# Cores 2 and 3: one plain fp32 block for the queries and latent keys; cores 2 to 7: another order of products and weight splits in the first tiles of layer A's out-projection

## The diff under test

For cores 2 and 3 (`fused`: no sample tile, no shared tile, N >= 6) `project_own` and `prepare_latent` give way to one block, `own_queries`. Its weights are loaded whole and used as plain fp32 with one matmul each; `norm_b` is multiplied into the transposed x (`scale_own`), `norm_cq` into the transposed cq, and the norm of cq into the queries when they are read. The loads start when the last out-projection product is done (`y_done`). The cq weights, which core 3 loaded and split in tiles 2 to 5, no longer are.

```diff
@@ class Late
-        self.early_cq = N >= 7
-        self.split_cq = self.early_cq and not role.shared
+        self.plain = None
+class Plain:
+    def load(self, sp, dram, raw):
+        col = KVL + ROPE
+        for k in range(KC):
+            sp.dma_start(self.w[:, k, 0:QL], dram["w_b"][k * P:(k + 1) * P, col:col + QL]).then_inc(self.cq_loaded, 16)
+        sp.dma_start(self.gcq, dram["norm_cq"]).then_inc(self.uq_loaded, 16)
+        for k in range(3):
+            sp.dma_start(self.uq[:, k, :], dram["w_uq"][k * P:(k + 1) * P, :]).then_inc(self.uq_loaded, 16)
+        for u in range(2):
+            c0 = QL + 512 * u
+            for k in range(KC):
+                sp.dma_start(self.w[:, k, c0:c0 + 512], dram["w_b"][k * P:(k + 1) * P, col + c0:col + c0 + 512]).then_inc(self.g_loaded[u], 16)
...
@@ layer_a_heads, sync engine, behind the tiles
+                if plain:
+                    sp.wait_ge(y_done, 2 * N)
+                    plain.load(sp, dram, raw)
                 store_latents(N - 1)
@@ own_queries, tensor engine (new)
+            def latent_query(j):
+                if j == 0:
+                    pe.wait_ge(plain.cq_loaded, 16 * KC)
+                for k in range(KC):
+                    last = pe.matmul(ps[:, CQ[j], 0:QL], plain.y[:, k, rows(j)], plain.w[:, k, 0:QL], start=k == 0, stop=k == KC - 1)
...
+                for c in range(3):
+                    for k in range(3):
+                        last = pe.matmul(ps[:, c, :], cqT[:, k, rows(j)], plain.uq[:, k, c * 512:(c + 1) * 512], start=k == 0, stop=k == 2)
...
+                for k in part:
+                    last = pe.matmul(ps[:, 3, :], plain.y[:, k, rows(j)], plain.w[:, k, QL + 512 * u:QL + 512 * (u + 1)],
+                                     start=k == 0, stop=k == KC - 1)
...
+                    last = pe.matmul(ps[:, LAT[h // 2], h % 2 * KVL:(h % 2 + 1) * KVL], qnT[:, h, :], uk[:, h, :], start=True, stop=True)
...
+            for j in range(OWN):
+                latent_query(j)
+            for p in range(min(N, 4)):
+                turn_keys(p)
+            turn_cq(0)
+            for p in range(4, N):
+                turn_keys(p)
+            if OWN > 1:
+                turn_cq(1)
+            for j in range(OWN):
+                if j:
+                    gates(j, 0, range(KC))
+                queries_of(j)
+                if j == 0:
+                    gates(j, 0, range(KC))
+                else:
+                    gates(j, 1, range(0, 3))
+                turn_qn(j)
+                gates(j, 1, range(0, 4) if j == 0 else range(3, 5))
+                up(j)
+                turn_rotary(j)
+                gates(j, 1, range(4 if j == 0 else 5, KC))
+                turn_latents(j)
@@ build
-            prepare_latent(nc, dram, begin, ctx, role, whole, latents, cqT, (uv, *queries_up), (qlT, qrT), (ckvT, kr), ident, consts)
+            if fused:
+                own_queries(nc, dram, begin, ctx, spent, role, late.plain, pending, latents, (qlT, qrT), (ckvT, kr), gate, uv, whole, consts, ident)
```

```diff
@@ out_projection, tensor engine
+                    if fill and t == 1:
+                        out(t, 1, range(0, 4))
                     if t >= 1:
                         turn("x", t - 1, 0)
                         turn("x", t - 1, 1)
                     if lead:
                         between(t)
-                    out(t, 1, range(0, 4))
+                    if not (fill and t == 1):
+                        out(t, 1, range(0, 4))
@@ out_projection, scalar engine (the same on the vector engine)
+                    if t == 0:
+                        act.wait_ge(gains_loaded, 16)
+                        if fill:
+                            for n in late_items(0):
+                                split_item(n)
...
-                    for n in late_items(t):
+                    for n in after_tile(t):
                         split_item(n)
@@ out_projection, sync engine
-                    for n in late_items(t):
-                        load_item(n)
+                    if not (fill and t == 1):
+                        for n in late_items(t):
+                            load_item(n)
+                    if t == 0 and fill:
+                        for n in late_items(1):
+                            load_item(n)
```

More of the change, by code:

```diff
@@ L129, in __init__ @@
         self.cq_at = self.w_at + 2 * self.RAW
-        self.early_cq = N >= 7
-        self.words = max(2 * KC * N * P, self.cq_at + (KC * QL if self.early_cq else 0))
-        self.key_words = max(2 * N * P, KC * QL if self.early_cq else 0)
-        self.split_cq = self.early_cq and not role.shared
+        shared_cq = KC * QL if role.shared else 0
+        self.words = max(2 * KC * N * P, self.cq_at + shared_cq)
+        self.key_words = max(2 * N * P, shared_cq)
+        self.plain = None
     def place(self, full, store, keys, latents, kpe, gains):
@@ L146, in place, with __init__, hold @@
         self.dkv = by_row(self.w_at, KVL + ROPE), by_row(self.w_at + self.RAW, KVL + ROPE)
-        self.cq = (by_row(self.cq_at, QL), keys[:, 0:KC * QL].rearrange("p (k n) -> p k n", k=KC)) if self.split_cq else None
         self.gate = by_row(0, 384), by_row(self.w_at, 384)
+class Plain:
+    WIDE = 2 * 2 * KC * 512
+    def __init__(self, role, near, far, layer, asked):
+        OWN = len(role.own)
+        words = QL + D
+        self.y = near(layer, "own_y", [P, KC, OWN * P])
+        up = self.WIDE - KC * words
+        self.w = far(asked, "own_w", [P, KC, words], F32)
+        rest = far(asked, "own_w_uq", [P, up], F32)
+        self.uq = rest[:, 0:3 * HEADS * (P + ROPE)].rearrange("p (k n) -> p k n", k=3)
+        self.gcq = rest[:, 3 * HEADS * (P + ROPE):3 * HEADS * (P + ROPE) + 3]
+    def hold(self, kept):
+        self.cq_loaded, self.uq_loaded, self.uk_loaded = kept("own_cq_loaded"), kept("own_uq_loaded"), kept("own_uk_loaded")
+        self.g_loaded = [kept(f"own_g_loaded{u}") for u in range(2)]
+    def load(self, sp, dram, raw):
[9 more added lines that the diff above has]
+                sp.dma_start(self.w[:, k, c0:c0 + 512], dram["w_b"][k * P:(k + 1) * P, col + c0:col + c0 + 512]).then_inc(self.g_loaded[u], 16)
+            if u == 0:
+                for k in range(2):
+                    sp.dma_start(raw[:, 2 * k:2 * k + 2, :].rearrange("p a n -> p (a n)"),
+                                 dram["w_ukT"][:, k * 1024:(k + 1) * 1024]).then_inc(self.uk_loaded, 16)
 class Lead:
@@ L200, in layer_a_heads @@
     late = late_store
+    plain = late.plain if late else None
     fill = late is not None and N >= 6
@@ L294, in layer_a_heads @@
             dk_rope, kpe_ready, ckv_ready = sem("d_rope"), sem("d_kpe_ready"), sem("d_ckv_ready")
+        if plain:
+            own_scaled = sem("q_own_scaled")
+            plain.hold(kept)
         if lead:
@@ L379, in late_items, with after_tile @@
                 return range(FIRST + 2 * KC + 4 * t, FIRST + 2 * KC + 4 * t + 4)
[L380 to L383, removed]
+            return range(0)
+        def after_tile(t):
+            if fill and t < 2:
+                return late_items(1) if t == 0 else range(0)
+            return late_items(t)
         def target(n):
@@ L389, in target @@
                 return wh[:, h % 2, k, :], wl[:, h % 2, k, :], 512, ga[:, k:k + 1] if h < HEADS else None
-            high, low = late.dkv if h == HEADS + 2 else late.cq
-            return high[:, k, :], low[:, k, :], KVL + ROPE if h == HEADS + 2 else QL, late.gains[:, h - HEADS - 2, k:k + 1]
+            high, low = late.dkv
+            return high[:, k, :], low[:, k, :], KVL + ROPE, late.gains[:, 0, k:k + 1]
         def x1_count(t, parity):
@@ L430, in load_item @@
                     width = target(n)[2]
-                    col = 0 if h == HEADS + 2 else KVL + ROPE
-                    src = dram["w_b"][k * P:(k + 1) * P, col:col + width]
+                    src = dram["w_b"][k * P:(k + 1) * P, 0:width]
                 elif h >= HEADS:
@@ L1008, in last_tile @@
                 for p in range(3, N):
+                    if p == 5:
+                        act.wait_ge(own_used, len(BLOCKS))
+                        act.activation(lead.kept, bank_q[:, 0:2 * P], ACT.Tanh, scale=0.5).then_inc(g_tanh, 1)
                     keep_keys(p)
-                act.wait_ge(own_used, len(BLOCKS))
-                act.activation(lead.kept, bank_q[:, 0:2 * P], ACT.Tanh, scale=0.5).then_inc(g_tanh, 1)
             def out_projection():
@@ L1032, in out_projection @@
                                        accum_out=x_ssq[:, t, j:j + 1]).then_inc(x_squared, 1)
-                    if t == 0:
-                        act.wait_ge(gains_loaded, 16)
                     if lead and t >= 2:
@@ L1187, in lo, with scale_own @@
                     dve.tensor_tensor(lead.y[:, 4 * j:4 * j + 4, :], own, gain, ALU.mult).then_inc(own_scaled, 1)
+                if plain and kind == "x" and t in role.own_at and t < N - 1:
```

(62 more changed lines are left out.)

247 lines of the change are left out of this document (added).

## The program it belongs to

```python
# layer A: differential attention, then
x = x + o @ w_out_a                                    # out-projection, x: 1024 wide
kv_a = rmsnorm(x, norm_kv) @ w_dkv                     # 1024 -> 256 + 64, every frame
ckv  = rmsnorm(kv_a[..., :256], norm_ckv)
kpe  = rope(kv_a[..., 256:], pos)
# layer B: latent attention, own frames only
cq, g = split(rmsnorm(x, norm_b) @ w_in_b, [384])      # 1024 -> 384 + 1024
q = (rmsnorm(cq, norm_cq) @ w_uq).reshape(.., 8, 128 + 64)
q = concat([q[..., :128], rope(q[..., 128:], pos)])
o = mla(q, ckv, kpe)                                   # scores, softmax, values
x = x + (o * silu(g)) @ w_out_b
y = rmsnorm(x, norm_f)
```

## The kernel as it stood

| | us |
|---|---|
| three timed runs | 806.68, 803.75, 792.83 (median 803.75) |
| profiled execution, its own time | 794.86 |
| its span on the slowest core (core 3) | 792.6 |
| spans of cores 0, 1 | 635.4, 666.9 |
| spans of cores 2, 3 | 786.3, 792.6 |
| spans of cores 4 to 7 | 780.4, 772.1, 772.2, 776.2 |
| TensorE busy on core 3 | 715.1 (90%) |
| VectorE, ScalarE, GpSimd busy on core 3 | 462.6, 418.9, 224.8 |

### Profiler output for the unedited kernel

One profiled execution on the slowest core, in us unless ns is written; L12 is line 12 of the kernel. 1 busy time (PEld: TensorE's weight loads), 2 busy tenths in 40 slices (PEclk: granted clock), 3 DMA queues, 4 the chain that ended last, 5 costly groups with the idle time before them and its releaser, 6 DMA issues. The chain is left out here.

```text
span 792.6 us, 11640 instructions; the slowest of 8 cores (635.4 to 792.6 us)
## 1 busy us (share of the span) xinstructions
PE 715.1 (90%) x3682; PEld 599.8 (76%) x3682; DVE 462.6 (58%) x1134; ACT 418.9 (53%) x1192; POOL 224.8 (28%) x465
## 2 busy tenths in 40 slices
PE   3699999999999999999999997979999666789974
PEld 2478888888888888888888886858888655678863
DVE  3578767767677677677677677544333235633321
ACT  4577666656656656566566566442232136535430
POOL 0244444444444444344344343101111100000000
PEclk9899999999999999999999998999999777999998
DMA  6752112111111111111112122462420174600010
GB/s 201 211 180 64 41 34 67 38 40 61 37 52 50 37 50 54 36 50 54 50 35 66 39 65 85 125 194 77 127 63 1 62 241 134 253 1 1 1 54 29
DMA packets 49931, 60.57 MB, mean 76 GB/s; under 512 B 5696, under 2 KB 34112, under 8 KB 49856
## 3 DMA queue, kind: packets, MB, share of 16 engines
q1 hardware_dynamic: 49568, 59.16, 24.1%
q10 hardware_dynamic: 288, 0.52, 0.2%
HBM read 53.74 MB, written 5.93 MB: 75 GB/s over the span
## 5 line engine op out<-in xcount | busy, mean ns | idle before, releaser
L111 PE MATMUL core_a_pj<-core_wide_h,core_a_store 128*128 128x512 f32 x504 | 211.3, 419 | 12.8 <-DVE core_wide_l L1144 12.0
L113 PE MATMUL core_a_pj<-core_wide_h,core_a_store 128*128 128x512 f32 x504 | 201.3, 399 | 0.0
L112 PE MATMUL core_a_pj<-core_wide_l,core_a_store 128*128 128x512 f32 x504 | 200.8, 398 | 0.0
L111 PEld LDWEIGHTS core_a_pj<-core_wide_h,core_a_store 128*128 128x128 f32 x504 | 96.7, 192 | 30.9 <-DVE core_a_store L1154 13.5
L1070 ACT ACTIVATE core_a_p<-core_a_sc,core_a_nmax 128x128 f32<-128x128 f32 (+6 forms) x112 | 76.9, 688 | 72.5 <-DVE core_a_nmax L1313 69.1
L113 PEld LDWEIGHTS core_a_pj<-core_wide_h,core_a_store 128*128 128x128 f32 x504 | 96.2, 191 | 22.9
L112 PEld LDWEIGHTS core_a_pj<-core_wide_l,core_a_store 128*128 128x128 f32 x504 | 97.0, 192 | 17.6
L1420 POOL TENSOR_TENSOR core_a_roped<-core_a_xcos,core_a_xsin 128x128 f32<-128x128 f32 x112 | 76.2, 699 | 59.6 <-DVE core_a_xsin L1362 59.6
L1056 ACT ACTIVATE core_a_aT<-core_a_tr 128x512 f32<-128x512 f32 (+2 forms) x80 | 37.6, 470 | 80.8 <-PE core_a_tr L657 80.7
L1313 DVE TENSOR_REDUCE core_a_nmax<-core_a_sc 128x1 f32<-128x128 f32 (+6 forms) x112 | 77.4, 691 | 3.8
L636 PE MATMUL core_a_sc<-core_a_keys,core_a_q 128*128 128x384 f32 (+5 forms) x160 | 59.2, 375 | 2.6 <-DVE core_a_keys L1335 2.6
(11 more groups left out here) (217 smaller groups left out, 1332.2 us busy)
## 6 DMA issues: line engine op xcount, KB each, us to landing
raw<-in_w_in_a SPq DMA_DIRECT2D x62, 256.0 KB, 2.8
raw<-in_w_b SPq DMA_DIRECT2D x24, 192.0 KB, 3.7
raw<-in_w_out_a SPq DMA_DIRECT2D x16, 256.0 KB, 3.7
core_w_out_b<-in_w_out_b SPq DMA_DIRECT2D x2, 2048.0 KB, 14.8
core_oin<-in_x SPq DMA_DIRECT2D x7, 512.0 KB, 7.5
scratch_o<-core_a_og SPq DMA_DIRECT2D x56, 64.0 KB, 1.5
core_oin<-scratch_o SPq DMA_DIRECT2D x7, 512.0 KB, 5.6
core_a_p<-in_x SPq DMA_DIRECT2D x7, 512.0 KB, 4.0
```

Of the source, the lines that this page charges most:

```text
L111: pe.matmul(out, stat[0], mov[0], start=first, stop=False)
L112: pe.matmul(out, stat[0], mov[1], start=False, stop=False)
L113: return pe.matmul(out, stat[1], mov[0], start=False, stop=last)
```

## Forecast, written ahead of the run

Slowest core bounds the time: core 3, at 792.6 us, loses 17.3 and some 16 us, gains 12, ending near 771; cores 4 to 7 then set 777 + 2.3, about 779, nudged to 781 us, between 773 and 796.

## Measured

The edit saved 1.3% of the run time.

| | kernel before | kernel after |
|---|---|---|
| six timed runs each, median | 793.9 us (789.53 to 806.68) | 789.9 us (781.12 to 799.35) |
| ratio, after to before | | 0.9871, 95% interval 0.9826 to 0.9917 |
| median of the runs of after that the ratio compares | | 783.3 us |
| span of core 2, profiled execution | 786.3 | 777.8 |
| span of core 3 | 792.6 | 776.6 |

The change makes the kernel 1.3% faster, which is within 2%. In the profiled execution after (799.35 us) cores 6 and 7 ran at a lower granted clock, 0.944 and 0.948, and took 795.7 and 797.1 us, so only its cores 0 to 5 are read here; nearly all executions drawn out in this way are left out of the ratios, and of the medians in the table of the experiments.

The account below looks back on a forecast made before the run.

Parts of the forecast that it names:

- cores 4 to 7 would set the time at about 777 + 2.3 us: Core 4 ends at about 777 us; the execution's time stands 2.3 us above the longest span, about 779.
- forecast 771: Core 3's end after the change, a fall of about 21 us.
- The likeliest class: Whole kernel faster by over 2%, chance 0.52; within 2% 0.44, slower by over 2% 0.04.
- 17.3 us of waits for split weights go: Core 3, TensorE idle 10.1 and 4.2 us for cq and gate weights, 3.0 for query up-projection; all go.
- The plain form needs 16 us less of TensorE: New block's products on core 3: plain fp32 about 27 us, three-fold form about 43 to 48.
- the forecast's sum: Columns counted for the new block's TensorE time: 8 x 1408, 9 x 512 and 8 x 256.
- New waits of 12 us for about 5 MB of weights: New block: loads start only after the last out product; with the dependent chain of copies, 12 us against the gain.
- Core 2 falls as much as core 3 or more: Core 2, with two own tiles and the same splits, falls by about 21 us or more.
- Cores 4 to 7 gain 3 us from the order: Moved product fills a 3.4 us wait, earlier split removes 2.1 us; 3 of these 5.5 us counted.
- the forecast 21: Core 3's total fall in us, from split waits and TensorE time saved, less new waits.

Follow-up runs that it names:

- the first timing: The whole change against the kernel before; ratio 0.9871, 783.3 us in the runs compared.
- the other: The whole change, unchanged, timed again beside the kernel with later loads and splits put back; ratio to before 0.9908, 782.7 us.

## Looking back

### Why the prediction's time held and several of its steps did not

The measured outcome and its cause: the kernel became 1.3% faster (ratio 0.9871, interval 0.9826 to 0.9917) because the plain block, the new block of cores 2 and 3 with whole fp32 weights and one matmul for each product, took stalls out of these two cores. On core 3 TensorE's idle time between the out-projection and layer B's attention fell from 25.3 to 13.6 us, its busy time only from 44.1 to 40.9 us. With the plain block alone the ratio was 0.9919, and with the reordering of products, loads and splits alone 1.0002. The gain stopped at 1.3% because core 2 and cores 4 to 7 then ended together, at 780.3 and 780.7 us.

- That core 3 would no longer be the slowest, and that cores 4 to 7 would set the time at about 777 + 2.3 us: right in kind, but core 2 ended level with them. Core 3 fell from 789.3 to 775.0 us (forecast 771). The time was 783.3 us in the runs that the ratio compares and 789.9 us as the median of all six, within the stated 773 to 796; the point was 781. The likeliest class was put at faster by over 2% (0.52), and the change landed within 2% (0.44). The kernel before took 791.5 us in further runs, not the 803.75 of the first three, so the same time after is a smaller gain.
- 17.3 us of waits for split weights go: overstated. The part of 10.1 us held only 6.3 us of waiting for split weights; 3.8 us of it was TensorE waiting for the old block to end, and that did not go. What went was 6.3, 4.2 and 3.0 us, 13.5 in all, and besides it 5.9 us of shorter waits of the old blocks (2.4, 1.9, 1.1 and 0.5) that the sum did not have.
- The plain form needs 16 us less of TensorE: this step failed, and in its sign. I took the 385 ns of one record of a 256-column plain product for the whole product, and the 400 to 430 ns of one fp32r record for its share of time. But the 56 products of that attention stand in 112 records, and records overlap. By start times at a granted clock of 1.00, a three-fold 384-column product on core 2 before took 0.52 us (a record every 0.173 us, 1.35 ns a column); eight plain 512-column products on core 3 after took 7.03 us, 0.88 us each, 1.72 ns a column. So plain fp32 costs 27% more TensorE time per column, where the forecast had it about 36% below. Over the 17920 columns of the forecast's sum that is, as an estimate, 31 us against 24, some 7 us more in place of 16 less. On core 2 the cq and gate products were busy 41.1 us against 36.0 and the query up-projection 15.9 against 12.5. On core 3 busy time still fell by 3.2 us, at a granted clock that rose from 0.80 to 0.87. The Trainium skill ("FP8 and Floating Point Precision", section TensorE Precision Notes) states that true fp32 makes four passes through the array. If one fp32r matmul is one pass, four times the 0.23 us of a 512-column one is 0.92 us, an estimate; 0.88 was measured, so the trace agrees within 5%.
- New waits of 12 us for about 5 MB of weights: near in size on core 3, wrong in kind and in the bytes. The block loads 8960 KB (1536 for cq, 2304 for the up-projection, 4096 for the gate, 1024 for the latent queries). Its one long wait was 10.3 us, 6.5 more than the 3.8 before, and it was not for weights: those of the first product had landed 13 us earlier. It waited until the sync engine had issued 30 transfers, 0.43 to 0.72 us each, and two stores behind them, since the old block ends only then. With 18 of the 30 issued in the new block the wait was 3.8 us. The Trainium skill ("Trainium Kernel Development and Optimization", section Key Constraints) says that issuing DMAs from several engines only saves the sequencer's issue time; here the 30 loads took 17.7 us to issue on one engine, and no run issues them from several.
- Core 2 falls as much as core 3 or more: wrong. It fell from 786.9 to 780.3 us, core 3 by 14.3. Two own tiles bring twice the dearer matmuls but the same number of weight splits, and its wait at the block's end was the longer one, 15.5 us. So core 2 became a core that sets the end.
- Cores 4 to 7 gain 3 us from the order: wrong, they gained nothing (779.0 us before, 780.7 after in the first timing; 778.9 before and 778.8 after in the other). The half product did fill the 3.4 us wait, but the weight split was also moved in front of tile 0's add. There ScalarE waited 5.4 us for the rows from memory, VectorE waited for ScalarE, the add stood behind them, and TensorE's wait grew to 5.7 us. I had counted what the earlier split removes and not what stands behind it in the same queue. With the loads and splits put back and the product order kept, the wait was 0.6 us, the last of these cores ended at 775.4 us and the ratio was 0.9847.
- Luck: core 3's fall of 14.3 us came within 7 us of the forecast 21 because the missing 16 us of TensorE time was partly made up by a wait that was smaller than it was put at, by short waits that were not in the sum, and by the higher clock. In its stretch 13.5 and 5.9 us of waits went, 6.5 and 0.9 us came, and busy time fell by 3.2 us: about 15 us, where 14.9 were measured. And any fall of core 3 beyond 10 to 12 us leaves the time to the other cores, so an error beyond that could not show in it. The nearness of 783.3 to 781 is no evidence for the sum.
- The floor: with both faults taken out (18 loads issued in the new block, splits put back), cores 2 and 3 ended at 764.5 and 764.7 us, yet the time was 778.7 us, no less than the 779.7 us with the splits alone put back beyond what runs differ by. What cores 2 and 3 save beyond the end of cores 4 to 7 is worth nothing.

Open: with the plain block alone most times stood 3.5 to 5.3 us above the longest span instead of 1.6 to 3.0, which no span explains. How the gain splits on core 3 between fewer waits and the higher clock that went with them (0.80 to 0.87) was not separated.

### What to carry to other kernels

Before a duration from a row goes into a sum, divide the group's own busy time by the number of products in the source: records of one product can be two, and pipelined records overlap, so the mean of one is neither the cost nor the pace. An engine's program is a queue: an operation moved forward brings its wait along for everything behind it, and a long series of transfers issued at a block's end delays the engines at its boundary, even one whose data is there. Where roles on different cores end within a few per cent of each other, sum each of them, the one with most repeats too, and stop the gain at the next.

### What the runs showed of the hardware

- A plain fp32 product of 512 columns took 0.88 us against about 0.70 us (3 x 0.232, by the start times on core 4) for three fp32r matmuls, at a granted clock of 1.00. The plain block still won, as TensorE no longer waited for splits by VectorE and ScalarE: VectorE's busy time in the stretch on core 3 fell from 34.5 to 12.6 us, ScalarE's from 33.6 to 12.5.
- Issue time of the sync engine was longer with more transfers in front: on core 3 in the kernel after, 16 loads of 256 KB took 0.63 us each to issue, and the 128 KB store behind the 30 transfers 2.69 us (1.10 us on core 2); with the later loads issued in the new block the first eight of them took 0.46 us each, and the store, then ahead of them, 0.34 us.
- With cores 2 and 3 done 12 us before them, cores 4 to 7 were not faster (776.6 us, against 775.4 with only the splits put back).
